# One key-norm reciprocal in the decay stage, and work moved between the front stages of a hybrid decoder layer

### Which function is being tuned?

```python
mod = c_act @ w_ada[l] + b_ada[l]                  # shift, scale, gate, twice
p = u @ w_in[l]                                    # all head groups at once, then token shift
# RWKV-7 group, 8 heads of 64, 512 tokens
w_log = -softplus(-(w0 + tanh(pw) @ w2)) - 0.5; decay = exp(-exp(w_log))
a = sigmoid(a0 + pa @ a2)
kk = (pk * k_k).reshape(B, S, H, N)
kk = kk / maximum(sqrt(sum(kk * kk, axis=-1, keepdims=True)), 1e-12)
k = pk * (1.0 + (a - 1.0) * k_a)
o = _rwkv7_scan(r, decay, k, v, -kk, kk * a)       # then group norm, bonus, gate
# DSA group: indexer top-k keys, softmax attention over them
x = layernorm(alpha * x + (1 + gate1) * concat(rwkv, dsa) @ W_out)
x = layernorm(alpha * x + (1 + gate2) * MoE(u))    # top 4 of 32 experts
```

### What was edited?

It has five parts.

- In `prepare` the squares of each head are summed into 32 rows (16 for each head), the four pairs side by side in one bank, and one square root, one maximum and one reciprocal over 128 x 512 serve all. Four matmuls with `head_pick`, a matrix of ones made by GpSimd, spread the result into four banks, which VectorE's product reads. `prod` and `kk_squares` get four buffers each.
- The bias rows of the second modulation and its row pieces are computed from the stage's start on, between the lora products and the transposes of v. `gate_sig` moves behind the squares, and ScalarE copies the finished rows before the exponentials of pairs 2 and 3.
- The lora weights are loaded in `attend`, into a part of `cat` that is free once the index scores are done.
- In `attend` the spread of the roots stands before the bias matmuls; row pieces 0 and 1 and the transposes of `c_lat` stand between the first eight index scores, and VectorE copies `c_tm` behind its first eight additions.
- The zeros are written in `project`, from 128 partitions x 512, and no longer in `scan`.

```diff
@@ project
+        zeros = e(nc.sbuf_tensor("zero_rows", [P, D // 2], F32))
+            sp.wait_ge(zeros_ready, 1)
+            for at in UNWRITTEN:
+                sp.dma_start(sh.y_dram[at:at + C, :].rearrange("r (a n) -> (r a) n", a=2), zeros[:, :]).then_inc(y_zeroed, 16)
+            for at in UNWRITTEN_HALVES:
+                sp.dma_start(sh.y_dram[at:at + HALF_C, :].rearrange("r (a n) -> (r a) n", a=2), zeros[0:C, :]).then_inc(y_zeroed, 16)
             sp.wait_ge(late_in, 16)
+            sp.wait_ge(y_zeroed, 16 * (len(UNWRITTEN) + len(UNWRITTEN_HALVES)))
@@ attend, SP
+            sp.wait_ge(idx_done, len(idx_units))
+            sp.dma_start(sh.w2a2[0:C, :], io["rwkv_w2"][0]).then_inc(lora_in, 16)
+            sp.dma_start(sh.w2a2[C:P, :], io["rwkv_a2"][0]).then_inc(lora_in, 16)
@@ attend, TensorE
+            pe.wait_ge(rinv_ready, 1)
+            pe.matmul(bank[1][:, :], ones[0:1, :], root[0:1, 0, :], start=True, stop=True).then_inc(spread_done, 1)
...
-            for n in range(2):
-                rows_piece(n)
...
             for n in range(HEADS):
                 index_scores(n)
+                if n == 3:
+                    for i in range(NT):
+                        last = pe.transpose(bank[0][:, i * P:(i + 1) * P], c_lat[:, i * P:(i + 1) * P], ident)
+                    last.then_inc(c_turned, 1)
+                if n in (4, 6):
+                    rows_piece(n // 2 - 2)
@@ prepare, TensorE
             for g in range(NPAIR):
                 pe.wait_ge(kk_squared, g + 1)
-                if g >= 2:
-                    pe.wait_ge(kk_rooted, g - 1)
-                pe.matmul(bank[4 + g % 2][:, :], sh.const("half"), sqk[:, g % 2, :], start=True, stop=True).then_inc(kk_summed, 1)
+                last = pe.matmul(bank[4][32 * g:32 * g + 32, :], sh.const("half")[:, 48:80], sqk[:, g, :], start=True, stop=True)
+            last.then_inc(kk_summed, 1)
+            for g in range(NPAIR):
                 if g >= 1:
                     pe.wait_ge(v_copied, g)
                 for i in range(NT):
                     last = pe.transpose(bank[6][:, i * P:(i + 1) * P], sh.pT[:, V0 + g, i * P:(i + 1) * P], ident)
                 last.then_inc(v_turned, 1)
+                rows_piece(4 + g)
+            pe.wait_ge(sig_ready, 2 * NPAIR)
+            pe.wait_ge(root_step, 2)
+            pe.wait_ge(pick_ready, NPAIR)
+            for g in range(NPAIR):
+                rows = slice(32 * g, 32 * g + 32)
+                pe.matmul(bank[g][:, :], pick[rows, :], root[rows, :], start=True, stop=True).then_inc(kk_spread, 1)
@@ prepare, VectorE (pair(g) is scan, rate, difference, key, bonus product)
-                if g >= 2:
-                    v.wait_ge(bonus_done, g - 1)
-            for g in range(NPAIR):
-                v.wait_ge(kk_rooted, g + 1)
-                v.tensor_scalar(root[:, g, :], root[:, g, :], 1e-12, None, ALU.max).then_inc(root_step, 1)
-                v.reciprocal(root[:, g, :], root[:, g, :]).then_inc(root_step, 1)
-                v.tensor_tensor(sh.pT[:, KK0 + g, :], sh.pT[:, KK0 + g, :], root[:, g, :], ALU.mult).then_inc(kk_ready, 1)
+            for g in range(3):
+                pair(g)
+            v.wait_ge(kk_rooted, 1)
+            v.tensor_scalar(root[:, :], root[:, :], 1e-12, None, ALU.max).then_inc(root_step, 1)
+            v.wait_ge(root_step, 1)
+            v.reciprocal(root[:, :], root[:, :]).then_inc(root_step, 1)
+            pair(3)
+            for g in range(NPAIR):
+                v.wait_ge(kk_spread, g + 1)
+                v.tensor_tensor(sh.pT[:, KK0 + g, :], sh.pT[:, KK0 + g, :], bank[g][:, :], ALU.mult).then_inc(kk_ready, 1)
```

120 lines of the change are left out of this document (62 added, 58 removed).

### What did one profiled run look like?

How to read it: one execution, slowest core, us unless ns; L and a number is a source line. 1 busy time by engine, 2 the same in 40 slices (tenths; PEclk the granted TensorE clock), 3 DMA queues, 4 the chain that set the end, 5 groups by cost and what they waited for, 6 DMA issues and landing times. The chain is left out here.

```text
span 1727.2 us, 22879 instructions
## 1 busy us (share of the span) xinstructions
PE 1538.7 (89%) x9376; PEld 761.9 (44%) x9376; DVE 538.6 (31%) x1105; ACT 255.7 (15%) x510; POOL 130.2 (8%) x116
## 2 busy tenths in 40 slices
PE   5998897677888979999979999999999998899974
PEld 1784274277774544343313333444443433334321
DVE  0223995854445755212100211121011011102104
ACT  1322555322221110000000000000000000000000
POOL 1350000011110001000000000000000000000003
PEclk9999998688778969999989999999999999999997
DMA  8422300589005268998999899999999999998997
GB/s 344 176 69 86 146 1 7 200 208 207 17 3 192 110 214 323 403 368 318 408 416 394 346 406 416 426 417 419 425 417 420 420 414 414 415 414 344 360 386 274
DMA packets 95695, 507.03 MB, mean 294 GB/s; under 512 B 13111, under 2 KB 24292, under 8 KB 43940
## 3 DMA queue, kind: packets, MB, share of 16 engines
q1 hardware_dynamic: 78118, 469.34, 69.2%
q0 software_dynamic: 5520, 19.27, 3.1%
q10 hardware_dynamic: 11952, 16.95, 2.8%
HBM read 472.22 MB, written 33.29 MB: 293 GB/s over the span
## 5 line engine op out<-in xcount | busy, mean ns | idle before, releaser
L1785 PE MATMUL ps_big<-w_gu_raw,xT_big 128*128 128x512 f32 x704 | 310.8, 599 | 1.9 <-ACT xT_big L2005 1.2
L1785 PEld LDWEIGHTS ps_big<-w_gu_raw,xT_big 128*128 128x128 f32 x704 | 132.4, 191 | 165.2 <-issue 160.1
L1808 PE MATMUL ps_y<-w_out_sb,hT_big 128*128 128x512 f32 x352 | 156.3, 597 | 2.1 <-DMA w_out_sb<-w_dn_dram 2.1
L1790 PE MATMUL ps_small<-w_gu_raw,xT_small 128*64 128x512 f32 x512 | 115.6, 597 | 5.1 <-DMA w_gu_raw<-w_gu_dram 5.1
L1790 PE MATMUL ps_big<-w_gu_raw,xT_big 128*64 128x512 f32 x448 | 101.9, 598 | 8.1 <-DMA w_gu_raw<-w_gu_dram 7.8
L2058 DVE COPY hT_small<-ps_small 128x256 f32<-128x256 f32 (+1 forms) x17 | 9.4, 550 | 295.6 <-PE ps_small L1780 295.6
L1808 PEld LDWEIGHTS ps_y<-w_out_sb,hT_big 128*128 128x128 f32 x352 | 65.1, 190 | 80.3 <-issue 76.2
L1977 ACT ACTIVATE cat_tm<-cat_tm 128x1024 f32<-128x1024 f32 (+1 forms) x18 | 16.0, 891 | 560.0 <-DVE cat_tm L2066 560.0
L1796 PE MATMUL ps_small<-w_gu_raw,xT_small 128*32 128x512 f32 x576 | 70.9, 621 | 11.8 <-DMA w_gu_raw<-w_gu_dram 11.8
L2081 DVE TENSOR_SCALAR cat_tm<-ps_small 128x256 f32<-128x256 f32 (+1 forms) x17 | 9.4, 551 | 221.7 <-PE ps_small L1790 125.1
L1790 PEld LDWEIGHTS ps_small<-w_gu_raw,xT_small 128*64 128x64 f32 x512 | 34.5, 136 | 76.0 <-issue 60.5
(11 more groups left out here) (431 smaller groups left out, 2044.6 us busy)
## 6 DMA issues: line engine op xcount, KB each, us to landing
w_gu_raw<-w_gu_dram SPq DMA_DIRECT2D x256, 1024.0 KB, 19.3
w_out_sb<-w_dn_dram SPq DMA_DIRECT2D x128, 1024.0 KB, 20.7
w_out_sb<-w_ada_dram SPq DMA_DIRECT2D x16, 1024.0 KB, 7.7
y_dram<-zero_rows SPq DMA_DIRECT2D x60, 256.0 KB, 4.9
w_out_sb<-w_ada_dram SPq DMA_DIRECT2D x16, 512.0 KB, 10.8
y_dram<-modb ACTq DMA_DIRECT2D x11, 512.0 KB, 7.7
w_in_sb<-w_in_dram ACTq DMA_DIRECT2D x5, 1024.0 KB, 5.1
w_out_sb<-w_out_dram SPq DMA_DIRECT2D x1, 4096.0 KB, 12.7
```

Of the source, the lines that this page charges most:

```text
L1785: last = pe.matmul(ps[:, q, :], xT[:, n, :], wg[n][:, q * 512:(q + 1) * 512], start=False, stop=(n == NG - 1))
L1790: last = pe.matmul(ps[HB * (q % 2):HB * (q % 2) + HB, q // 2, :], xT[:, n, 0:HB], wg[n][:, q * 512:(q + 1) * 512], start=False, stop=(n == ...
L1808: last = pe.matmul(ps_y[:, q, :], hT[:, (2 * n + k) * P:(2 * n + k + 1) * P], wd[:, n, k, q * 512:(q + 1) * 512], start=False, stop=(n == ...
```

### What were the times without the change?

| | us |
|---|---|
| runs: median of 3 (lowest, highest) | 1723.98 (1721.87, 1725.86) |
| profiled execution | 1729.02 |
| its span, first to last instruction | 1727.2 |
| PE busy / PEld busy | 1538.7 (89%) / 761.9 (44%) |
| DVE, ACT, POOL busy | 538.6, 255.7, 130.2 |
| HBM read, written | 472.22 MB, 33.29 MB |
| project, attend | from 0 and from 148.2 |
| prepare, scan | from 279.7 and from 343.2 |
| route | from 526.5 |

### What happened to the run time?

The edit saved 1.6% of the run time.

| | runs | median us (lowest, highest) |
|---|---|---|
| before | 4 | 1724.92 (1721.87, 1730.35) |
| changed | 4 | 1698.41 (1696.16, 1701.97) |

The ratio is 0.9841, with a 95% interval of 0.9812 to 0.9870. The change takes 26.5 us off; 1694.4 was forecast, with a range of 1685 to 1704. The profiled execution of the changed kernel took 1696.16 us, its span is 1694.3. Against the span before (1727.2) that is 32.9 us, more than the medians say: one execution is one draw, and the stages have to be read one by one.

A forecast was written before the change was run, and what follows sets the result against it. Each front stage counts by its last engine: VectorE bounds the decay stage, TensorE's ladder the scan. 26.0 + 2.0 + 5.3 − 3.7 = 29.6 us takes 1729.0 to 1699.4 profiled; less 5.0, median 1694.4, range 1685 to 1704.

The forecast's parts named there:

- Decay stage: Stage `prepare`: 26.0 us gained, 3.5 from an earlier opening and 22.5 from VectorE's shorter chain.
- All three terms: Decay stage: VectorE's stall gone, 10.9 us; fewer reciprocals and maxima, 11.6; lora weights there at once, 3.5.
- The two slacks of 1.8 and 2 us: Decay stage: the square root is ready 1.8 us before needed, the first spread of the reciprocal 2 us before.
- The high clock at the opening: Decay stage opening: TensorE at the high clock, so ScalarE starts 3.5 us earlier; at the low clock 1.7.
- the rival with the low clock: Openings at low clock: decay stage 24.1, attention 0, scan 1.6 us gained; 1698.3 us in all, chance 0.14.
- Attention: Attention's opening: spread 3.2 us earlier, 0.6 given back twice, net 2.0 us gained; bounds 4.5 gained, 2 lost.
- The copy: Attention: VectorE's copy of `c_tm` moves from idle time into its bound chain and costs 0.6 us.
- the late q steps: Attention: two q steps follow late behind TensorE's moved transposes and row pieces, costing 0.6 us.
- Ladders: Scan, rounds one and two: without zero writes TensorE's ladders take 20.24 us like the third, 5.3 us gained.
- Clock in the scan: Scan: round one's state recurrence falls to the low clock, 3.7 us lost; possible values 0 or 3.7.
- the rival's case: Scan: round one's recurrence stays at the high clock; 33.3 us gained in all, 1690.7 us, chance 0.22.
- Zero writes in the projection: Projection: the moved writes end before the next stage and cost nothing; bounds 0 and 3 us lost.

The follow-up runs named there:

- prod_ring: Kernel before with four buffers for the bonus products and no wait for the bonus matmuls, nothing else: median 1723.26 us, ratio 0.9975.
- ring_again: Second set of runs of the kernel before with four bonus product buffers and no wait for the bonus matmuls: median 1724.11 us, ratio 0.9992.
- again: The changed kernel, unaltered, run and profiled a second time: median 1696.95 us, ratio 0.9818 to the kernel before.
- attend_mix: Changed kernel, early spread kept, but c_lat transposed and c_tm copied before the index scores: median 1689.68 us, ratio 0.9787 to the kernel before.
- zeros_scan: Changed kernel with the zeros written in the scan again, from 64 partitions: median 1704.20 us, ratio 0.9855 to the kernel before.

### Why was the prediction right, and where not?

- **Decay stage, 26.0 forecast, 26.4 measured** (24.7 as the mean of two profiles of each kernel). All three terms came out in the stage: stall and weights each by a run of its own, the reciprocals by the rows. The two slacks of 1.8 and 2 us were 2.0 and 2.1. The high clock at the opening was taken for the likely case; it was there in two of eight profiles with early weights, so 24.1 was the better value, and the rival with the low clock was underrated. That the stage's gain passes whole into the program's time, which the prediction took from the barriers, was not shown: `prod_ring` and `ring_again` have medians 3.9 and 2.6 us lower, with decay stages 11.2 and 8.7 shorter than in the first profile before.
- **Attention, 2.0 forecast, 3.7 lost** (1.8 lost in `again`). This step failed. The early spread came as said in the first profile, 3.2 us, and gave 2.4 in `again`. The copy was priced 0.6 and was 0.7. But the late q steps were priced at 0.6 and cost 1.5, as TensorE waits for `c_tm` with the scores behind it: the added wait has a queue behind it, and I counted only its own length. And 3.2 and 2.4 us of head start at `q_lat` are 2.4 and 1.0 at the first addition. In the first profile the index matmuls between them ran slower, 9.41 us where before had 8.80, at a clock that was low in part of the stretch both times. By `attend_mix` the early spread is worth 1 us, and the late copy loses 3.
- **Ladders, 5.3 forecast, 5.4 by the windows of `zeros_scan`** (4.9 with the openings). The step held. The gaps marked issue go with the writes (up to 1.56 us in the five profiles with them, none in the nine without). The Trainium skill, Runtime: NRT & Kernel Launch, Instruction fetch mechanics, has the refill mostly hidden; by that the ladders would have been alike. Without the writes the trace agrees, no gap; beside them it does not, and the measurement decides. That the gaps are waits for instruction packets is shown by the packets' times; why the packets come late beside the writes is not.
- **Clock in the scan, 3.7 lost forecast, 2.8 won on average.** This step failed. The prediction let round one fall to the low clock and left the other rounds as they were. Round one did fall, to 11.0 or 11.1 us, in five of the nine profiles without writes in the scan; but in none of the nine did more than one recurrence run low, where four of the five with writes had two. So a low round came in place of others, not on top of them. The first profile of the changed kernel had none at all, the rival's case, which stood at 0.22.
- **Zero writes in the projection, 0 forecast.** Projection 147.4 to 148.9 us with them, 147.7 to 148.2 without. The group fetched at 60.89 now is cast 16.8 us later, as before; nothing starves.
- **From a profiled execution to the median, 5.0 us off.** This was taken from one profiled execution. The changed kernel's was the lowest of its four runs: 1699.4 was forecast for it and 1696.16 measured, and the median lies 2.25 above it, not 5.0 below.
- The misses, 5.7 us too good in the attention and 12.3 too bad in the scan in the first profiles (4.7 and 8.4 as means of two profiles of each kernel), went against each other and left the profiled execution 3.2 us better than forecast; the step to the median made that 4.0 worse. The range held the time by its width; the likeliest sum was near it partly by luck.

### What carries over to other kernels?

Price an added wait by what stands behind it in its queue, and put copies where their engine is idle: the same early spread lost 2 us or more with the copy late and won 1 with it early. A stall that is removed alone may come back as lateness of whatever was last beside it; here 11 us of stall gave medians 2.6 and 3.9 us lower, with row pieces and a 4 MB load behind them left late and a low clock behind both. Before explaining a stage's length by a program, profile the same program twice: differences of 2 to 4 us in one stage, at two levels of the clock, are no property of the order.

### What was not expected of the hardware?

A write stream of zeros at 211 GB/s beside small matmuls makes TensorE pause for up to 1.56 us, 1 to 4 us in a ladder of 20, though the ladder's own stretch moves 3 GB/s without them. Each pause ends 1.3 to 1.6 us after a packet of 16 KB of instructions has landed. The same zeros written beside the projection's large matmuls, from twice the partitions and with 396 GB/s in all from 41 to 107 us, cost nothing that can be seen. The recurrence of 100 small matmul records takes 6.8 us at a granted clock of 1.00 or 11.1 at 0.51 in the same program, and which round is hit changes from one execution to the next.
